# Value gathers of a hybrid decoder step: closer behind the dots, with more row buffers and smaller coefficient chunks

### What is the reference?

```
u = peer_u[eb]
act = jax.nn.gelu(jnp.einsum('thkd,td->thk', u, xb, preferred_element_type=jnp.float32))
return jnp.einsum('thk,thkd->td', (gb * act).astype(xb.dtype), peer_v[eb])
```

```
merged = jax.nn.sigmoid(ga) * out_a + jax.nn.sigmoid(gb) * out_b
return jnp.einsum('bld,de->ble', merged, w_out), new_kv, new_conv, new_ssm
```

### What was edited?

- Tile 0's coefficients are made after 8 dots of tile 1 (they came after two heads of it), value gathers come 8 dots behind (they came 40 behind), and `groups_by` follows. After the mark of tile 1's coefficients its groups come at most two a mark.
- Two more row buffers: number 20 is spare, number 21 for values. Room for them comes from `wide` (two buffers of 16 tokens in place of 32), from `z_tanh` (the tanh of z is written to `z` itself), and from buffers that are laid over others.
- ScalarE spreads 16 tokens' coefficients at a time, 8 chunks a tile.
- In pass 1 the samples' rows of the output product are made by four column groups, each with two of the eight k, whose parts `sum8` adds up by a matmul after a ScalarE copy.
- After the pass, what is left of tile 1 is `LEFT` groups, and the embedding's pieces are placed by it.

```diff
-SKEW = 40
+SKEW = 8
+CHUNK = 16
+N_CHUNKS = P // CHUNK
...
+                if (n, h, q) == (1, 0, 0):
+                    steps += [("coef", 0, 0, 0)]
...
-            if (n, h) == (1, 1):
-                steps += [("coef", 0, 0, 0)]
...
-    groups = max(0, (dots - SKEW + 6) // 4) + max(0, mark - MARK_GELU[1]) * RATE // 2
-    return min(groups, 32 if mark <= MARK_COEF[1] else 64)
+    groups = max(0, (dots - SKEW) // 4) + max(0, mark - MARK_GELU[1]) * RATE // 2
+    return min(groups, 32 + 2 * max(0, mark - MARK_COEF[1]))
...
-EARLY = max(0, 4 * (IN_PASS - 32) + 4)
+EARLY = max(0, 4 * (IN_PASS - 32) + 8)
...
-BASE_U, BASE_V, SPARE, LATE_U, LATE_V = (0, 1, 2, 3, 8, 9), (4, 5, 6, 7), (10, 11), (12, 13, 14, 15), (16, 17, 18, 19)
-N_ROWS = 20
+BASE_U, BASE_V, SPARE, LATE_U, LATE_V = (0, 1, 2, 3, 8, 9), (4, 5, 6, 7, 21), (10, 11, 20), (12, 13, 14, 15), (16, 17, 18, 19)
+N_ROWS = 22
...
-    wide = [m.at(R + 10240 + 1056 * i, 1056) for i in range(2)]
+    wide = [m.at(R + 10240 + 544 * i, 544) for i in range(2)]
...
-                done = z_count(p, j, t)
-                if done:
-                    act.wait_ge(a["z_ready"], done)
-                nc.scalar.activation(z_tanh, bank[unit % 2][:, :], ACT.Tanh, scale=0.5).then_inc(a["z_tanh"], 1)
+                if 4 * p + j:
+                    act.wait_ge(a["z_used"], 4 * p + j)
+                nc.scalar.activation(z[:, t], bank[unit % 2][:, :], ACT.Tanh, scale=0.5).then_inc(a["z_tanh"], 1)
...
-                    last = V_PLACE[n, 32 * i - 33] if i >= 2 else V_PLACE[n - 1, 32 * i + 95]
+                    last = V_PLACE[n, CHUNK * (i - 1) - 1] if i >= 2 else V_PLACE[n - 1, P + CHUNK * (i - 1) - 1]
...
+            def sample_out(j, u):
+
+                w, out = next_unit((0, "out", j), u)
+                for k in range(8):
+                    at = 32 * (k % 4)
+                    last = nc.tensor.matmul(out[at:at + 32, :], merged[:, k, 0:32], w[:, 512 * k:512 * k + 512],
+                                            start=(k < 4), stop=(k >= 4), skip_group_check=True)
+                last.then_inc(a["proj_ready"], 1)
...
-                if group % 8 == 0:
-                    pe.wait_ge(a["chunk_ready"], 4 * n + group // 8 + 1)
+                if group % 4 == 0:
+                    pe.wait_ge(a["chunk_ready"], N_CHUNKS * n + group // 4 + 1)
...
-                if group == IN_PASS - 32 + 5:
+                if group == 31 - 2 * LEFT // 3:
                     ple_turn(0)
-                if group == IN_PASS - 32 + 10:
+                if group == 31 - 3 * LEFT // 8:
                     ple_products(0)
```

More of the change, by code:

```diff
@@ L239, in groups_by @@
     dots = sum(4 for key in SIDE[:side_done(mark - 1)] if key[:2] == ("dots", 1))
-    groups = max(0, (dots - SKEW + 6) // 4) + max(0, mark - MARK_GELU[1]) * RATE // 2
-    return min(groups, 32 if mark <= MARK_COEF[1] else 64)
+    groups = max(0, (dots - SKEW) // 4) + max(0, mark - MARK_GELU[1]) * RATE // 2
+    return min(groups, 32 + 2 * max(0, mark - MARK_COEF[1]))
 IN_PASS = groups_by(N_MARKS - 1)
-EARLY = max(0, 4 * (IN_PASS - 32) + 4)
+EARLY = max(0, 4 * (IN_PASS - 32) + 8)
 MARK_KEPT = next((mark for mark in range(N_MARKS) if groups_by(mark - 1) >= 32), N_MARKS)
-CHUNK_MARK = [next((mark for mark in range(N_MARKS) if groups_by(mark - 1) >= 8 * place - 8), N_MARKS) for place in range(8)]
-CHUNK_MARK[4:] = [max(mark, MARK_COEF[1]) for mark in CHUNK_MARK[4:]]
+CHUNK_MARK = [next((mark for mark in range(N_MARKS) if groups_by(mark - 1) >= (place - 1) * CHUNK // 4), N_MARKS)
+              for place in range(2 * N_CHUNKS)]
+CHUNK_MARK[N_CHUNKS:] = [max(mark, MARK_COEF[1]) for mark in CHUNK_MARK[N_CHUNKS:]]
+LEFT = 64 - IN_PASS
 def gather_order():
@@ L1205, in mixer_and_peer @@
     x = m.at(5184, 2048).rearrange("p (n d) -> p n d", n=T)
-    W = 7296
+    W = 7232
     xpad = [m.at(W + 1036 * i, 1036).rearrange("p (c t) -> p c t", c=4) for i in range(2)]
@@ L1210, in mixer_and_peer @@
     tanh = m.at(W + 4184, 1056).rearrange("p (c t) -> p c t", c=4)
[L1211 to L1219, removed]
+    rows = m.at(W + 5240, 768).rearrange("p (k c) -> p k c", k=T)
+    xdt = m.at(W + 6008, 512).rearrange("p (k e c) -> p k e c", k=T, e=4)
+    xdt_end = m.at(W + 6520, 512).rearrange("p (k e c) -> p k e c", k=T, e=4)
+    z = m.at(W + 7032, 1024).rearrange("p (k c) -> p k c", k=T)
+    decay = [m.at(W + 8056 + 512 * i, 512).rearrange("p (e t) -> p e t", e=4) for i in range(2)]
+    off = m.at(W + 9080, 256)
+    cb_kept = m.c(C_RES)
+    h_out = m.at(W + 9336, 256).rearrange("p (c n) -> p c n", c=2)
     gates = m.at(W, 16 * WX).rearrange("p (c t) -> p c t", t=WX)
@@ L1229, in mixer_and_peer @@
     keys = m.at(W + 7360, 2048).rearrange("p (c k) -> p c k", c=16)
-    ffn_row = m.at(W + 9504, 1024)
+    ffn_row = [m.at(W + 9504, 1024), m.at(0, 1024)]
     w_gate = m.at(0, 8192).rearrange("p (j k n) -> p j k n", j=2, k=8)
@@ L1236, in mixer_and_peer @@
     x_row = [m.at(12288 + 1024 * i, 1024) for i in range(2)]
[L1237 to L1241, removed]
+    p_cols = [t.rearrange("p (k t) -> p k t", k=2) for t in (m.at(14336, 256), m.c(C_CAUSAL, 256))]
+    end_row = m.at(14592, 1024)
+    hx_s8 = m.at(15616, 1024)
+    s_row = m.at(15616, 1024, N_S)
+    coef_w = m.at(16640, 64).rearrange("p (k b) -> p k b", k=N_US)
     R = 17856
@@ L1245, in mixer_and_peer @@
     late = [m.slot[i // 4][:, 1024 * (i % 4):1024 * (i % 4) + 1024] for i in range(8)]
-    row_buf = ring + [m.c(C_EXPAND, 1024), m.c(C_EXPAND + 1024, 1024), m.attT_flat[0][:, 0:1024], m.c(C_SEL, 1024)] + late
+    row_buf = ring + [m.c(C_EXPAND, 1024), m.c(C_EXPAND + 1024, 1024), m.attT_flat[0][:, 0:1024], m.c(C_SEL, 1024)] + late + \
+        [m.at(R + 11328, 1024), m.at(16832, 1024)]
     slots = [m.slot[0], m.slot[1], m.at(R + 4096, 4096)]
     scores_in = m.at(R + 8192, 2048).rearrange("p (c k) -> p c k", c=16)
-    wide = [m.at(R + 10240 + 1056 * i, 1056) for i in range(2)]
+    wide = [m.at(R + 10240 + 544 * i, 544) for i in range(2)]
     state = [m.at(R + 2048 * i, 2048).rearrange("p (c b n) -> p c b n", c=2, b=8) for i in range(2)]
@@ L1322, in mixer_and_peer @@
                  "tap_ready", "pad_ready", "tails", "conv_ready",
-                 "tanh_ready", "xc_ready", "z_tanh", "z_ready", "zs_part", "zs_kept", "zs_sum", "zs_tanh", "zs_ready",
+                 "tanh_ready", "xc_ready", "z_tanh", "z_used", "zs_part", "part_kept", "part_sum", "zs_tanh", "zs_ready",
                  "turn_ready", "turn_free", "xdt_ready", "acs_ready",
@@ L1328, in mixer_and_peer @@
                  "squares", "inverse", "roots", "scaled", "ys_steps", "ys_sum", "ys_root",
-                 "y_turned", "y_columns", "gates", "merged", "x_in", "xs_in", "x_ready", "x_spilled", "row_in", "keys_in",
+                 "y_turned", "y_columns", "gates", "merged", "x_in", "x_ready", "x_spilled", "row_and_keys_in",
                  "ffn_square", "ffn_inverse", "ffn_root", "ffn_scaled", "ffn_turned", "ffn_columns", "score_ready",
@@ L1364, in _ @@
                             sp.wait_ge(a["h_stored"], 16 * G)
-                        sp.dma_start(ffn_row, ins["norm_rows"][0].partition_broadcast(P)).then_inc(a["row_in"], 16)
+                        sp.dma_start(ffn_row[p], ins["norm_rows"][0].partition_broadcast(P)).then_inc(a["row_and_keys_in"], 16)
                         if p == 0:
@@ L1370, in _ @@
                             sp.wait_ge(a["s_done"], 1)
-                            sp.dma_start(x_s, ins["x_sample"]).then_inc(a["xs_in"], 16)
+                            sp.dma_start(x_s, ins["x_sample"]).then_inc(a["x_in"], 16)
                         else:
@@ L1382, in _ @@
                         sp.wait_ge(a["merged"], 4 * (p + 1))
-                        sp.dma_start(keys.rearrange("p c k -> p (c k)"), ins["keys"]).then_inc(a["keys_in"], 16)
+                        sp.dma_start(keys.rearrange("p c k -> p (c k)"), ins["keys"]).then_inc(a["row_and_keys_in"], 16)
                     if what == ("pq", 1):
@@ L1479, in take @@
                     pool.wait_ge(w["out_ready"], 12)
+                    if b == 21:
+                        pool.wait_ge(w["merge_rows"], 2)
+                elif b == 20:
+                    pool.wait_ge(a["s_score"], 1)
                 elif b in LATE_U + LATE_V:
@@ L1571, in sample_part @@
                 if j:
-                    act.wait_ge(a["zs_sum"], j)
-                nc.scalar.copy(zs_part, bank[3][:, :]).then_inc(a["zs_kept"], 1)
+                    act.wait_ge(a["part_sum"], j)
+                nc.scalar.copy(zs_part, bank[3][:, :]).then_inc(a["part_kept"], 1)
             def sample_gate(j):
-                act.wait_ge(a["zs_sum"], j + 1)
+                act.wait_ge(a["part_sum"], j + 1)
                 if j:
@@ L1742, in merge @@
                         beside(mark)
+                else:
+                    for j in range(2):
+                        unit = FIRST[0, "out", j] + (T if j == 0 else 0)
```

(97 more changed lines are left out.)

### What does the profiler show before the change?

The page is one execution under the profiler, slowest core; times in us unless marked ns, Lnnn a source line. Parts: engine busy times, 40 slices in busy tenths (PEclk is TensorE's granted clock), DMA queues, the critical chain, the costliest instruction groups (busy, mean ns, idle before and its releaser), DMA issues.

```text
span 2741.2 us, 24229 instructions
## 1 busy us (share of the span) xinstructions
PE 1922.0 (70%) x8502; PEld 1146.5 (42%) x8502; DVE 1472.6 (54%) x3330; ACT 481.0 (18%) x1274; POOL 1175.6 (43%) x1179
## 2 busy tenths in 40 slices
PE   7997999989989987488765765997124234434676
PEld 3444776668665556466533443554001001100212
DVE  3344367751148778579866443023698976653001
ACT  1123155531021223133311100011000100001011
POOL 2101011100015344334355565546476777677672
PEclk9897799989999995689977887998557566756998
DMA  6535246544349777757577998999999999999994
GB/s 239 195 139 195 100 171 213 193 157 156 138 173 359 255 275 254 284 186 249 208 288 287 362 348 325 407 402 361 372 406 410 409 409 409 369 409 407 394 399 169
DMA packets 189864, 786.89 MB, mean 287 GB/s; under 512 B 22160, under 2 KB 26576, under 8 KB 178480
## 3 DMA queue, kind: packets, MB, share of 16 engines
q0 software_dynamic: 161152, 588.44, 57.2%
q1 hardware_dynamic: 17424, 174.24, 16.6%
q10 hardware_dynamic: 11168, 22.66, 2.2%
HBM read 757.67 MB, written 27.59 MB: 286 GB/s over the span
## 4 chain that ended last, share of the span: by engine, by line
PE 37%; DVE 17%; DMA 14%; POOL 11%; issue 6%; ACT 3%; ACTq 0%; POOLq 0%; DVEq 0%
PE bank L2550 15%; POOL mem L1469 11%; DMA mem<-in_peer_v,mem 9%; DVE mem L2354 7%; PE bank L2801 5%; PE bank L780 4%; DMA mem<-in_peer_u,mem 4%; PE bank L2570 3%; PE bank L2721 2%; PE pair L2847 2%; DVE mem L2004 1%; PE pair L2627 1%; PE bank L831 1%; PE bank L798 1%; PE bank L2847 1%
## 5 line engine op out<-in xcount | busy, mean ns | idle before, releaser
L1469 POOL DMA_INDIRECT mem<-in_peer_u,mem x520 | 576.8, 1109 | 729.1 <-DVE mem L2354 377.9
L2801 PE MATMUL bank<-mem 128*32 128x512 f32 x2048 | 354.1, 830 | 604.5 <-DMA mem<-in_peer_v,mem 603.0
L1469 POOL DMA_INDIRECT mem<-in_peer_v,mem x520 | 513.3, 987 | 277.2 <-issue 140.6
L2550 PE MATMUL bank<-mem 128*128 128x264 f32 (+1 forms) x2688 | 619.5, 391 | 17.9 <-DVE mem L2022 16.0
L2550 PEld LDWEIGHTS bank<-mem 128*128 128x128 f32 x2688 | 519.3, 195 | 127.9 <-issue 28.0
L2801 PEld LDWEIGHTS bank<-mem 128*32 128x32 f32 x2048 | 75.4, 135 | 837.6 <-issue 833.2
L2354 DVE CUSTOM_DVE_ANT_0 mem<-mem,pair 128x1024 f32<-128x1024 f32 x256 | 302.4, 1217 | 169.3 <-DMA mem<-in_peer_u,mem 132.6
L2354 DVE CUSTOM_DVE_ANT_1 mem<-mem 128x1024 f32<-128x1024 f32 x256 | 301.2, 1221 | 84.1 <-DMA mem<-in_peer_u,mem 81.4
L780 PE MATMUL bank<-mem 128*128 128x512 f32 x576 | 269.9, 627 | 2.0 <-DVE mem L666 1.0
L780 PEld LDWEIGHTS bank<-mem 128*128 128x128 f32 x576 | 115.6, 205 | 146.0 <-issue 145.0
L2570 PE MATMUL bank<-mem 128*128 128x512 f32 x256 | 114.9, 602 | 0.0
(11 more groups left out here) (333 smaller groups left out, 2182.3 us busy)
## 6 DMA issues: line engine op xcount, KB each, us to landing
mem<-in_stream SPq DMA_DIRECT2D x74, 2048.0 KB, 8.7
mem<-in_peer_u,mem POOLq DMA_INDIRECT x520, 8.5
mem<-in_peer_v,mem POOLq DMA_INDIRECT x520, 10.0
mem<-in_cache POOLq DMA_DIRECT2D x32, 256.0 KB, 4.8
mem<-in_state_ssm POOLq DMA_DIRECT2D x16, 512.0 KB, 5.5
mem<-bc_spill POOLq DMA_DIRECT2D x8, 1024.0 KB, 5.4
out_ssm_sample<-mem POOLq DMA_DIRECT2D x16, 512.0 KB, 5.0
out_kv<-mem ACTq DMA_DIRECT2D x9, 512.0 KB, 10.3
```

Of the source, the lines that this page charges most:

```text
L1469: nc.gpsimd.indirect_dma_start(buf, None, ins[table], bass.IndirectOffsetOnAxis(idx, 0)).then_inc(arrived, 16)
L2550: last = nc.tensor.matmul(out[:, cols], w[:, width * k + P * t:width * k + P * t + P], src[:, k, cols], start=(k == 0), stop=(k == n_k - 1))
L2801: last = nc.tensor.matmul(acc[half][32 * j:32 * j + 32, :], wide[(group // 8) % 2][:, at:at + 32], row_buf[ROWS["v", i][0]][:, 512 * half: ...
```

### What were the times without the change?

| what | value |
|---|---|
| median of 3 runs | 2743.21 us |
| profiled execution | 2743.03 us, span 2741.2 us |
| TensorE busy | 1922.0 us (70%) |
| VectorE busy | 1472.6 us (54%) |
| GpSimd busy | 1175.6 us (43%) |
| ScalarE busy | 481.0 us (18%) |
| DMA | 786.89 MB, mean 287 GB/s |
| mean granted clock of TensorE | 0.821 |

### What was expected?

From about 1360 us the limit was taken to alternate between value matmuls waiting on their gathers and, at the end, a gather stream at about 405 GB/s. Gains of 75 less 40 gave some 35 us: 2708 us, range 2655 to 2738.

### Faster or slower?

Run time went down by 1.8%.

The kernel takes 2692.81 us in the median (2690.49 to 2694.16), 2741.47 us before in the same runs: ratio 0.9819, 95% interval 0.9801 to 0.9836, so 49 us less. The profiled execution has a span of 2692.4 us, against 2741.2 us.

The account below looks back on a forecast made before the run.

Parts of the forecast that it names:

- the value waits: PE's 123.7 us of waits for value rows, to 1700 us: a quarter, 30 us, comes back.
- The bound: On value waits: more than 30 us can't come, since DMA is at 0.96 to 1.01 in much of what follows.
- longer lead of a group's last gather: In pass 2, a value group's last gather gets some seven dots of lead where it had one; within the 30 us.
- seven groups moved into the pass: Pass 2 value groups 47 to 54: 36 us of DMA leaves the end, 18 taken back, 19 us more on PE.
- the samples' out rows: Samples' rows of pass 1's output product: 14.1 us should become about 5, 9 us less.
- 3 us for tanh in place and small chunks: Tanh of z written in place and ScalarE's smaller coefficient chunks: 3 us gained together.
- The way to the other side: Nearer value gathers delay pass 2's dots and scan from 1220 us, DVE takes the end's gain: about 2760 us; slower 0.08.

### Why was the prediction right, and which of its steps was wrong?

The forecast was 2708 us (2655 to 2738), faster by over 0.5% with a chance of 0.80. Measured were 2692.8 us against 2741.5 us, 49 us less where 35 were forecast. The direction and the range held; one term was half its size, and one cost was not seen.

**The main cause.** The value gathers got two more row buffers together with a lag of 8 dots in place of 40. Alone the buffers are worth half of what both are together, and the lag nothing. Compared are kernels without the wait on one new buffer that is told below. With 14 row buffers in pass 2, eight of them for values, and the short lag the kernel took 2668.5 us. It took 2730.8 us with 12 buffers (six for values) and the short lag, 2701.4 us with 14 buffers and the old lag, and 2730.6 us with neither. The buffers bring 29 us with the old lag and 62 us with the short one; the short lag brings nothing with 12 buffers and 33 us with 14. One buffer of the two, with the short lag, gave 2686.2 us.

The waits between 1250 and 1750 us show how the two go together. With 12 buffers the short lag takes GpSimd's wait for dot buffers from 122.0 to 36.2 us, but its wait for value buffers rises from 60.8 to 108.9 us and VectorE's wait for the dots' rows, which come by the same queue, from 74.1 to 138.8 us. With 14 buffers the last two are 77.0 and 90.8 us, and TensorE's wait for value rows falls to 61.6 us, from 101.8 us with 12. What that does to the DMA engines is seen in the stretches (length, busy us of the engines, clock, DMA share, GB/s). Before:

```profile
1250.00:1350.00 100.00, 79.40 (x334) 59.66 (x333) 83.91 (x205) 26.69 (x76) 34.77 (x27) 0.90 0.69 233
1350.00:1450.00 100.00, 62.51 (x285) 36.32 (x284) 69.83 (x164) 22.93 (x65) 48.70 (x40) 0.81 0.69 255
```

Short lag, 12 buffers:

```profile
1250.00:1350.00 100.00, 74.09 (x361) 46.67 (x360) 72.16 (x172) 23.55 (x67) 55.08 (x45) 0.88 0.80 287
1350.00:1450.00 100.00, 73.62 (x357) 44.77 (x356) 77.29 (x184) 25.09 (x72) 62.08 (x53) 0.89 0.92 338
1450.00:1550.00 100.00, 72.11 (x330) 45.02 (x328) 53.97 (x126) 20.10 (x37) 58.43 (x52) 0.83 0.92 341
1550.00:1650.00 100.00, 58.73 (x273) 37.22 (x273) 48.81 (x105) 4.22 (x10) 53.34 (x53) 0.78 0.86 318
```

Short lag, 14 buffers:

```profile
1250.00:1350.00 100.00, 86.08 (x412) 57.52 (x412) 79.27 (x191) 24.92 (x73) 55.23 (x47) 0.93 0.88 330
1350.00:1450.00 100.00, 78.45 (x378) 44.78 (x377) 83.92 (x197) 27.92 (x81) 69.75 (x58) 0.85 0.94 352
1450.00:1550.00 100.00, 75.71 (x362) 52.79 (x362) 56.13 (x131) 17.96 (x31) 62.95 (x60) 0.83 1.00 398
1550.00:1650.00 100.00, 68.18 (x337) 45.22 (x335) 50.31 (x100) 2.58 (x5) 65.39 (x58) 0.84 0.95 369
```

In the first 200 us 19.4 MB more are fetched than before with 14 buffers ((330 + 352 - 233 - 255) GB/s times 100 us), which would take 47 us at the 409 GB/s of the end; 53 value gathers are issued there where it was 22. Fetching early is not enough by itself: with 12 buffers 13.7 MB more are fetched in these 200 us too, but in the next 200 us that kernel moves 65.9 MB where the one with 14 buffers moves 76.7.

**Wrong in size: the value waits.** The prediction took a quarter, 30 us, back out of TensorE's 123.7 us of waits for value rows, and said that more can't come since DMA is full in much of what follows. Those waits fell to 64.4 us in the kernel after, and lag and buffers together brought 62 us of time. The bound looked at the stretches from 1500 us on and not at those from 1250 to 1450 us, where the DMA share could go from 0.69 to 0.88 and 0.94. Its reason holds in part. That value buffers hold up the queue is shown by the runs with 12 buffers. That eight value buffers are needed, to hold two whole groups of four, is not: seven gave some 45 of the 62 us. And the longer lead of a group's last gather, without the buffers, gave nothing.

**Not seen: the wait on the new buffer.** One of the two buffers lies over the samples' query columns, and the ninth dot gather of pass 1's head waits for the samples' scores before it may use it: GpSimd 24.9 us, then TensorE 21.3 us at the first rotary step (`rope_to()`) of pass 2. With that buffer kept from the dots' gathers ahead of the first value gather the kernel took 2668.5 us and not 2692.8 us. So 24.3 us were lost. That the sum came near the time is partly luck: the two misses, 32 us too little and 24 us not seen, go against each other.

**Right, and it canceled: seven groups moved into the pass.** The prediction gave 36 us of DMA time, took half back since VectorE becomes the limit behind the pass, and charged 19 us of TensorE in the pass, so that they count for about nothing. With the pass held to 47 groups the kernel took 2667.5 us, against 2668.5 us with 54: 15.7 us less behind the pass, 14.9 us more in it. Between 1950 and 2150 us VectorE is busy 192.4 of 200 us and DMA moves 371 GB/s, where with 47 groups these are 184.7 us and 406 GB/s.

**Right: the samples' out rows.** These rows of the output product now go through four column groups of TensorE; 9 us less were predicted, 7.5 us less measured from the start of the output product to the head. The Trainium skill, in "TensorE: Matmul & The Clock Gate", Part 3 on packing small matmuls, tells that small matmuls whose outputs lie in different column groups run at the same time, 2.38 times as fast for three; the trace agrees, with 14.1 us going to 3.64 us for four.

**Not borne out: 3 us for tanh in place and small chunks.** With neither lag nor buffers, but with these and the samples' rows, the kernel took 2730.6 us, 11.4 us less than before (5 to 12 by the interval). No cost of theirs shows, but they were not run without the samples' rows.

**The way to the other side** was that nearer value gathers delay the dots. VectorE's wait for the dots' rows did grow with 12 buffers, from 74.1 to 138.8 us, and the stretch from the scan's start to the last scores became 13.1 us longer (729.9 to 743.0). Behind it 13.1 us came back (845.0 to 831.9), so even there the kernel was not slower. The short lag also brings seven groups into the pass, and with 14 buffers these alone cost 14.9 us there and save 15.7 us behind it. So the 13.1 us are not shown to be the dots' delay. With 14 buffers and 47 groups in both, the short lag made that stretch 33.2 us shorter (707.0 to 673.8).

The balance: 11.4 us for the samples' rows and the rest, 62 us for buffers and lag, less 24.3 us for the wait on the new buffer, 49 us.

### What carries over to other kernels?

When one queue issues gathers for two consumers in a fixed order, a consumer with too few buffers stalls the other one too. Issuing its gathers earlier pays only with the buffers to hold them: here a shorter lag was worth 0 us with six buffers and 33 us with eight. The Trainium skill, in "Trainium Kernel Development and Optimization", Best Practices, asks for double buffering to overlap DMA with compute. The runs agree, if a group of four gathers is taken as the unit: eight buffers, two groups, took 62 us less than six. Seven took 44.6 us less already, so the gain does not wait for the whole second group.

A new buffer laid over live data brings that data's last reader as a wait. Look where in the queue its first use falls, and let something late in the order have it first: that was worth 24 us here.

Work moved out of a stretch that DMA bounds is worth its bytes only until the next engine fills, and it costs something where it goes: here 28 gathers, 36 us of DMA time, saved 15.7 us behind the pass and cost 14.9 us in it. Read the next engine's busy share in the same stretch first.

### What was not expected of the hardware?

The profiled run after starts pass 1's scan 5.7 us later than the one before (315.90 against 310.23 us at its first 128x264 product), though no work of the change lies ahead of it. 2.4 us of it are there already when the samples' attention starts (273.33 against 270.92 us at its first product). Most of the rest goes with the granted clock: in 250 to 300 us that was 0.53 against 0.57, and the last product of 24 records for the samples' attention took 5.34 us against 3.31 us. TensorE's timeline there, before and after:

```profile
278.37 4.39 PE L1030 MATMUL bank<-mem 128*32 128x512 f32 x24
282.69 3.31 PE L1035 MATMUL bank<-mem 8*32 8x512 f32 x24
```

```profile
280.89 5.50 PE L1034 MATMUL bank<-mem 128*32 128x512 f32 x24
286.33 5.34 PE L1039 MATMUL bank<-mem 8*32 8x512 f32 x24
```

Three more profiled kernels are the same as the kernel after up to this point, those with the short lag and 54 groups and with 12, 13 or 14 rows (row 20 late), and they start the scan at 307.35, 312.24 and 313.31 us. A shift of this size at one point of two profiles is thus no proof of a cost there. What made the clock fall in one and not in the other stays open.
